# Router of a hierarchical MoE block: tile 3 transposed before the logits, and unread products of ones on TensorE in three waits

## The edit

The transposes of tile 3 are written ahead of the logits of tile 0. `fill(n)` is new: n matmuls of a 128x128 matrix of ones with 512 columns of ones, into a bank that nobody reads between. 42 of them stand ahead of the wait for the selection, 9 behind the ranks, 26 behind the table. The wait for the constant masks goes ahead of the first of them.

```diff
             turn_second(0)
             turn_second(1)
             turn_second(2)
+            turn_second(3)
             route(0)
             route(1)
-            turn_second(3)
             route(2)
             route(3)
 
+            def fill(n):
+
+                for _ in range(n):
+                    pe.matmul(bank[7][:].rearrange("p (a b) -> p a b", a=4), ones_r[:],
+                              ones_r[:].unsqueeze(1).to_broadcast([P, 4, P]), start=True, stop=True)
+
+            pe.wait_ge(masks_ok, 4)
+            fill(42)
             pe.wait_ge(sel_ok, 1)
-            pe.wait_ge(masks_ok, 4)
...
             ins.then_inc(rank_mm, 1)
 
+            fill(9)
             pe.wait_ge(at_ok, 2)
             product(bank[3][:, 0:NE], [(at_rank[:, k, t], number[:, k, t]) for k in range(2) for t in range(NT)])\
                 .then_inc(tab_mm, 1)
-
+            fill(26)
```

## The program it belongs to

```python
def hierarchical_route(xf, w_rg, b_rg, w_re, b_re):
    g_logits = xf @ w_rg                                  # 8 groups
    g_prob = softmax(g_logits)
    _, g_idx = top_k(g_prob + b_rg, 1)
    g_w = take_along_axis(g_prob, g_idx)
    e_logits = take_along_axis((xf @ w_re).reshape(N, 8, 8), g_idx)
    e_prob = softmax(e_logits)
    _, e_local = top_k(e_prob + b_re[g_idx], 2)           # 2 of 8 experts
    e_sel = take_along_axis(e_prob, e_local)
    return g_idx * 8 + e_local, g_w * e_sel / sum(e_sel)

m = rmsnorm(h, g_moe)
ids, wts = hierarchical_route(m, ...)
h = h + moe_dispatch(m, ids, wts, w_e_gate, w_e_up, w_e_down)   # SwiGLU experts
```

## Baseline

| what | value |
| --- | --- |
| measured time, median of 3 | 1201.46 us |
| the profiled execution's own time | 1201.27 us |
| its span | 1198.4 us |
| mean granted TensorE clock over the span | 0.98 |
| PE busy | 1130.0 us (94%) |
| DVE busy | 854.5 us (71%) |
| ACT busy | 760.8 us (63%) |
| granted clock 545 to 550 us, 560 to 590 us, 600 to 610 us | 1.00, 0.50, 1.00 |
| eight transposes of 128x128 in the chain of waits: in the first expert, and in the loop | 1.96 us, 0.88 us |
| eight `gu_hi` matmuls of 512 columns in that chain: the first expert's, and the loop's | 3.64 us, 1.91 to 2.12 us |
| one matmul of 512 columns in that chain, loop | 0.23 us |
| idle time of VectorE ahead of its remainder of `xs` at 587.58 us | 0.85 us |

### Its profile

The page is one execution under the profiler, slowest core; times in us unless marked ns, Lnnn a source line. Parts: engine busy times, 40 slices in busy tenths (PEclk is TensorE's granted clock), DMA queues, the critical chain, the costliest instruction groups (busy, mean ns, idle before and its releaser), DMA issues.

```text
span 1198.4 us, 14824 instructions
## 1 busy us (share of the span) xinstructions
PE 1130.0 (94%) x5387; PEld 896.4 (75%) x5387; DVE 854.5 (71%) x978; ACT 760.8 (63%) x903; POOL 276.3 (23%) x175
## 2 busy tenths in 40 slices
PE   5999999999999999997599999999999999999997
PEld 4787778888888888886477777777777777777575
DVE  7589741333422624446899999999999999999774
ACT  6434752123322422225299999998999999999755
POOL 1021000000000401100135554443553344433100
PEclk9999999999999999996699999999999999999999
DMA  9102113322332143523689999999999999999521
GB/s 359 46 1 86 56 36 106 106 96 80 106 106 93 49 155 109 196 95 124 254 329 388 410 404 408 403 412 407 384 395 394 381 400 388 401 395 407 194 111 53
DMA packets 89271, 279.32 MB, mean 233 GB/s; under 512 B 16400, under 2 KB 50192, under 8 KB 63504
## 3 DMA queue, kind: packets, MB, share of 16 engines
q1 hardware_dynamic: 72480, 265.31, 57.0%
q0 software_dynamic: 9504, 8.42, 2.1%
q10 hardware_dynamic: 7248, 5.06, 1.4%
HBM read 283.46 MB, written 21.50 MB: 254 GB/s over the span
## 4 chain that ended last, share of the span: by engine, by line
PE 67%; DMA 17%; DVE 8%; ACT 4%; issue 3%; SPq 1%; POOLq 0%; DVEq 0%; ACTq 0%
DMA gu<-in_w_e_up_dram 14%; PE bank L1692 13%; PE bank L1690 13%; PE bank L1691 13%; PE bank L2019 5%; PE bank L2023 4%; DVE gu_lo L1534 4%; PE rows_bank L1690 3%; PE rows_bank L1691 3%; PE rows_bank L1692 3%; ACT gu_hi L946 2%; PE rows_bank L2011 2%; PE bank L1821 1%; PE rows_bank L1795 1%; PE bank L2031 1%
## 5 line engine op out<-in xcount | busy, mean ns | idle before, releaser
L1534 DVE TENSOR_TENSOR gu_lo<-gu,gu_hi 128x2048 fp32r<-128x2048 f32 x130 | 291.9, 2287 | 12.6 <-ACT gu_hi L946 11.7
L946 ACT ACTIVATE gu_hi<-gu 128x2048 fp32r<-128x2048 f32 x130 | 241.8, 1909 | 18.4 <-DMA gu<-in_w_e_up_dram 17.5
L1274 DVE TENSOR_TENSOR unit_lo<-unit_raw,unit_hi 128x2048 fp32r<-128x2048 f32 (+1 forms) x36 | 80.3, 2231 | 146.3 <-ACT unit_hi L837 146.3
L2019 PE MATMUL bank<-gu_hi,xs 128*128 128x512 f32 x520 | 138.2, 408 | 19.6 <-DVE xs L1547 19.0
L1540 DVE TENSOR_TENSOR dn_lo<-dn,dn_hi 128x2048 fp32r<-128x2048 f32 x65 | 148.3, 2281 | 1.1 <-ACT dn_hi L969 1.1
L837 ACT ACTIVATE unit_hi<-unit_raw 128x2048 fp32r<-128x2048 f32 (+1 forms) x36 | 65.5, 1821 | 127.7 <-PE bank L1692 106.9
L2023 PE MATMUL bank<-gu_lo,xs 128*128 128x512 f32 x520 | 129.1, 391 | 0.0
L2019 PEld LDWEIGHTS bank<-gu_hi,xs 128*128 128x128 f32 x520 | 93.8, 190 | 42.2 <-issue 20.3
L969 ACT ACTIVATE dn_hi<-dn 128x2048 fp32r<-128x2048 f32 x65 | 124.4, 1914 | 0.0
L621 POOL DMA_INDIRECT y_rows<-ysb,idx_y x33 | 56.7, 1719 | 260.6 <-ACT ysb L981 260.6
L2023 PEld LDWEIGHTS bank<-gu_lo,xs 128*128 128x128 f32 x520 | 97.8, 188 | 21.0
(11 more groups left out here) (430 smaller groups left out, 2285.3 us busy)
## 6 DMA issues: line engine op xcount, KB each, us to landing
gu<-in_w_e_gate_dram SPq DMA_DIRECT2D x65, 1024.0 KB, 9.4
gu<-in_w_e_up_dram SPq DMA_DIRECT2D x65, 1024.0 KB, 16.9
dn<-in_w_e_down_dram SPq DMA_DIRECT2D x65, 1024.0 KB, 12.5
unit_raw<-in_w_in_dram SPq DMA_DIRECT2D x20, 1024.0 KB, 5.0
unit_raw<-in_w_gproj_dram SPq DMA_DIRECT2D x8, 768.0 KB, 4.4
unit_raw<-in_w_mla_o_dram SPq DMA_DIRECT2D x4, 1024.0 KB, 4.6
unit_raw<-in_w_out_dram SPq DMA_DIRECT2D x4, 1024.0 KB, 4.8
wpg<-in_w_ple_gate_dram SPq DMA_DIRECT2D x4, 1024.0 KB, 16.1
```

The source lines that it names most:

```text
L946: act.activation(gu_hi[b][:, :, c].rearrange("p r k n -> p r (k n)"), gu[u][:, :, c].rearrange("p r k n -> p r (k n)"), ACT.Copy).then_inc ...
L1274: dve.tensor_tensor(unit_view(unit_lo[n % 2], n), unit_view(unit_raw[n % 3], n), unit_view(unit_hi[n % 2], n).bitcast(F32), ALU.subtract). ...
L1534: dve.tensor_tensor(*(m[:, :, c].rearrange("p r k n -> p r (k n)") for m in (gu_lo[u], gu[u])), gu_hi[u % 2][:, :, c].rearrange("p r k n - ...
L2019: pe.matmul(bank[GB[b]][:], xs2[b][:, k], gu_hi[b][:, :, k], start=(k == 0), stop=False)
```

## On the chip

New time over old: 0.9951, so close to no change.

The changed kernel took 1195.06 us (median of 5 runs, 1193.71 to 1198.1) beside 1202.18 us (5 runs) for the kernel before: ratio 0.9951, 95% interval 0.9938 to 0.9964. That is about 0.5% faster. The profiled execution took 1194.94 us with a span of 1193.2 us and a mean granted clock of 0.994 (before: 0.98).

A forecast was written before the change was run, and what follows sets the result against it. The prediction took one chain through TensorE, ScalarE and VectorE, mostly VectorE's, to bound the stretch from output projection to first expert. Its terms, 1.6 + 3.0 = 4.6 us off 1201.46, gave 1196.8 us, range 1191.5 to 1199.8.

The forecast's parts named there:

- The clock in the logits: Logits behind the filled gap: clock still falls; chance 0.2 it does not, 13 us nearer 8, time about 1192 us.
- Moving tile 3's transposes: Between logits of tiles 1 and 2: turning tile 3 moves into the 1.02 us wait ahead of them, minus 1.6 us.
- Forty-two products in the wait for the selection: In the 10.95 us wait: about eight at 0.43 us, the rest at 0.23, about 11.2 us, just fitting; ranks gain nothing.
- The table, the row transposes and the first gate and up product at full clock: Behind the ranks: full clock gives 0.9, 0.9 and 1.6 us, the last only partly taken; counted as 3.0 us.
- the earlier start lasts to the end: Expert loop: weight transfers wait for buffers this start frees, so the whole shift of 4.6 us lasts to the end.
- The feared overrun: Selection wait: clock stays low, forty-two products take 18 us of 11, other groups overrun by 1 and 4; about 1212 us.

## Review

### Why the prediction was right in its number and wrong in its parts

The main cause of the 0.5% is the place of tile 3's transposes, and it works in two ways that need each other. TensorE no longer stood idle ahead of the logits, and its clock stayed at 2.4 GHz through them: they took 7.42 us instead of 13.23 (which holds 1.6 us of the transposes). And the row stores and weights that stand in one queue ahead of the first gather started 6.3 us earlier, so that the gather did not hold the earlier chain back. The transposes of tile 3 moved alone, without any product of ones, gave the whole gain (1193.98 us beside 1200.32, ratio 0.9947; the full change 0.9951). That kernel with 1.2 us of idle time put back ahead of the logits took 1199.75 us beside 1199.93 and lost all of it; with only its row stores and weights held back some 4 us it took 1196.39 beside 1199.93.

- **The clock in the logits** was forecast to fall as before, with a chance of 0.2 that it would not. This is the step that failed. It fell after 1.02 us without work before; without that wait it stayed up in every profile taken (the full change; the transposes moved alone; the same with late weights; four products of ones in the wait). For this case the forecast had about 1192 us, and 1195.06 came, because the gain behind the logits was small (below). The Trainium skill, "TensorE: Matmul & The Clock Gate", under "HAM oscillation — how this bites in real kernels", describes waits of TensorE for DMA that drop it to half rate, so that the next work starts slow. The traces agree on the half rate (1.00 and 0.50, a pair of logit matmuls in 0.22 and 0.43 us). Here the wait was one for VectorE, it lasted 1.02 us, and the clock fell 2.5 us after it, in the middle of small matmuls.
- **Moving tile 3's transposes** was put at 1.6 us, their own time at half clock. That term held: they took the place of the wait, and the first logit came 3.86 us after the first transpose in both profiles. But the whole stretch gave 5.81 us: 1.6 for the transposes and 4.2 for the logits at full clock.
- **Forty-two products in the wait for the selection** were forecast to fit in about 11.2 us, eight of them slow. In the changed kernel they ran at full clock from the first, took 9.79 us and left 1.34 us idle. With the transposes put back between the logits they took 11.66 us, which is the forecast's case. Its 11.2 us were a little more than the 10.95 us of the wait; the counting matmuls behind them started some 0.3 us late, and the table (576.28) did not, as VectorE was busy until then.
- **The table, the row transposes and the first gate and up product at full clock** were put at 3.0 us. This term was mis-sized: 0.37 us came of it (-0.10, +0.50 and -0.77 us in the three stretches behind the logits). The table was 0.84 us shorter, but the gather behind it took 6.19 us instead of 4.85. The weights ahead of it in the other queue were as late as with the transposes alone, so that a gather issued 0.94 us earlier than there gained nothing by it. And the rows came 2.09 us after the last product of ones, and the clock fell inside the first gate and up group, which took 3.28 us instead of 3.64, where 2.11 is full speed. The size was not wrong everywhere. With the products alone, without the earlier transposes, the rows came after 0.81 us, the clock held, and the fourth gate and up product came 3.55 us earlier, 3.2 of it behind the logits (1197.4 us beside 1200.32, 0.22%). Beside the transposes the products added nothing that was measured.
- **That the earlier start lasts to the end** held: from the fourth expert's product to the end the spans are 585.16 and 584.96 us. That they agree so closely is partly luck, as the same stretch took 582.66 to 586.90 us in the profiles of the other kernels.
- **What the forecast left out** is a second effect of the same move. ScalarE's scaling of the rows stands behind its split of tile 3, and the rows' stores ahead of 7 MB of weights in one queue. All that started 6.3 us earlier. In every profile where the gather was issued with this stream still running, it landed within 3 us after the stream had run out: with the stream alone held back some 4 us, the gather took 7.89 us instead of 4.20, and the kernel took 1196.39 us beside 1199.93 (ratio 0.9983 instead of 0.9947), which takes away about half of the gain or more. With the clock kept up by four products of ones and the rows scaled only 1.7 us earlier than before, the kernel took 1198.4 us (ratio 0.9985), though its logits and transposes were 4.8 us shorter. The move was worth 0.5% because it brought both forward.

So 1.6 + 3.0 was forecast and 5.8 + 0.4 came. That 1196.8 us lay near 1195.06 is luck: one term was 4.2 us too small and the other 2.6 too large. The feared overrun, in which the clock does not rise under products of ones, did not come: where they began at half clock (the products alone), the clock was back at 0.98 in the mean of the stretch 565 to 570 us, some 4 us after their start.

### What to carry to other kernels

Look for short waits of TensorE ahead of a chain of small matmuls, and put work that is due anyway into them: here 1 us of idle time was followed by logits that took 4.2 us longer at half clock. Before a stretch is shortened, ask which transfer its successor waits for and what starts that transfer; here it hung on an instruction of ScalarE behind the same tile. Work that nobody reads has to reach to the next real work: here the clock held where the rows came 0.81 us after it and fell where they came 2.09 us after. Measure it without its companion changes before it is kept.

### What the runs showed of the hardware that was not expected

- The same kernel can keep or lose the clock. With 1.2 us of idle time put into the changed kernel, two of twelve executions took 1191.11 and 1192.07 us at a mean clock of 0.997 and 0.996, and nine took 1197.84 us or more at 0.989 to 0.992. The Trainium skill, "TensorE: Matmul & The Clock Gate", "What's actually happening", says that the point at which the clock changes varies between runs; the executions here agree in that they differ under one and the same kernel. What differed between those executions was not traced, nor why the unprofiled execution of 1195.2 us lies between them.
- An indirect gather from GpSimd's queue landed late behind loads of SyncE's queue: within 3.56 us after its issue when they were done, after 7.89 us when some 7 us of them were left. In the latter case its queue moved no packet from the issue at 574.60 to 579.00, then 118 packets to 581.00 beside 95 of SyncE's queue, and 167 more to 582.60; with the loads done it moved none for the first 1.4 us and 115 in the next. The Trainium skill, "DMA: Bandwidth & Descriptors", "Queues, rings and completion order", says that each DMA engine takes packets of the queues in turn. The packets from 579 to 581 us agree. What held the first of them back for 4.4 us behind the loads stays open.
- The gather of the full change took 2 us longer than with the transposes alone (6.19 and 4.20). It was issued 0.94 us earlier behind the first transpose (28.95 and 29.89 us) with the stream no earlier, which is one half; it also landed 1.05 us later (35.14 and 34.09). Its queue had moved 270 packets by 579.00, and the last 12 followed to 580.70. With all products of ones and the wait put back the rows were there by 34.21 us, so the products alone do not make the gather late; why the last packets came late stays open.
